# Far scan of a hybrid encoder block: which slot each ScalarE, VectorE and TensorE job stands in

### What does this kernel compute?

```python
logit_w = w0 + jnp.tanh(xw) @ w_up
w = jnp.exp(-LOG_DECAY_SCALE * jax.nn.sigmoid(logit_w))
a = jax.nn.sigmoid(a0 + xa @ a_up)
kd = k * (1.0 + (a - 1.0) * k_a)
kk = k * k_k / max(norm(k * k_k), NORM_EPS)          # per head
...
def step(state, inp):
    sa = jnp.einsum('bhvk,bhk->bhv', state, kk_t)
    state = (state * w_t[:, :, None, :] - sa[..., None] * (kk_t * a_t)[:, :, None, :]
             + v_t[..., None] * k_t[:, :, None, :])
    return state, jnp.einsum('bhvk,bhk->bhv', state, r_t)
```

### What was edited?

Nothing that is computed changes; the arithmetic, the tiles and their number stay, and the decay scan and its logits are issued in two halves. What moves:

- TensorE: `HALVES` places the 9 halves of a step differently over the slots (0, 1, 1, 2, 3, 3, 4, 5, 5 in place of 0, 0, 1, 2, 3, 4, 4, 5, 5); `turn_vb` goes from slot 1 to slot 0, `scores(k + 1)` from the end of slot 3 to right behind `level_x` of slot 4.
- VectorE: `decayed(k + 1)` goes from slot 2 to slot 3, behind that slot's mask; `low_n` from the start of slot 0 to slot 1; in slot 5 the first mask of the next step stands ahead of the masking of the scores; the shifts, the decay scan (now two halves, in slots 0 and 1), the mixed keys and the removal get new slots; `ready` is signalled before `removal`, which is a slot later.
- ScalarE: a slot's jobs are divided into those ahead of the level's copies (`early`: the evictions of the projection and the rates) and those behind (`late`: all others); `turn_v` is in slot 0, `turn_b` in slot 1 and `turn_k` in slot 3, behind `run_x`.

```diff
@@ -366,11 +367,14 @@
             return 6 * one + SMALL.index((kind, n))
 
         HALVES = [(at + LV * step, gap) for step in range(PER_SEG) for at, gap in
-                  ((0, 0), (0, 1), (1, 0), (2, 0), (3, 0), (4, 0), (4, 1), (5, 0), (5, 1))]
-        RAW_AT = [HALVES[2 * j + 1][0] + 1 for j in range(NS)]
-        SMALL = [("lora", 0), ("lora", 1), ("lora", 2), ("lora", 3), ("norm", 0), ("norm", 1)]
-        LORA_AT, NORM_AT, BACK_AT = (4, 5, 7, 8), 9, 13
-        LAST_SLOT = {s: 13 if s < FAR else 18 for s in range(NSEG)}
+                  ((0, 0), (1, 0), (1, 1), (2, 0), (3, 0), (3, 1), (4, 0), (5, 0), (5, 1))]
+        RAW_AT = [HALVES[2 * j + 1][0] + 1 for j in range(NS - 1)] + [13]
+        SHIFT_AT = (2, 4, 4, 6, 7, 8, 10, 12, 13)
+        SMALL = [("lora", 0), ("lora", 2), ("norm", 0), ("lora", 1), ("lora", 3), ("norm", 1)]
+        LORA_AT, NORM_AT, BACK_AT = (4, 7, 5, 8), (6, 9), 13
+        TANH_AT, SQUARE_AT, SCAN_AT, MIX_AT = 3, (5, 5, 7, 8), (6, 7), 10
+        SPLIT_AT, SPLIT_LO_AT, LOG_AT, ROOT_AT, KEYS_AT = 5, 9, 11, 12, 13
+        LAST_SLOT = {s: KEYS_AT + 1 if s < FAR else 18 for s in range(NSEG)}
 
 
...
-            def piece(s, i):
-                if i == NORM_AT and s + 1 < NSET:
-                    split_lora(s + 1)
+            def early(s, i):
                 if s == FAR and R_AT - 2 <= i < R_AT - 2 + HP:
                     split_r(i - R_AT + 2)
                 if i in RAW_AT or R_AT < i <= R_AT + HP:
@@ -500,36 +502,46 @@
                     else:
                         dst, mu = dest(F_V, s)[:, h, :], h * NPC + MU_V
                     copy(dst, proj[n % 2][:, 1:OWN + 1], raw_full, rest[:, mu:mu + 1])
-                if i == RAW_AT[0] + 1:
+                if i - 1 in LORA_AT:
+                    rates(s, LORA_AT.index(i - 1))
+                if s == FAR and BACK_AT < i <= BACK_AT + HP:
+                    rates(FAR + 1, i - BACK_AT - 1)
+
+            def late(s, i):
+                if i == SPLIT_AT and s + 1 < NSET:
+                    split_lora(s + 1)
+                if i == TANH_AT:
                     act.wait_ge(shifted, NS * s + 1)
                     own.link(nc.scalar.activation(wa[0:64, :], wa[0:64, :], ACT.Tanh))
                     copy(xwa_hi[:, :], wa[:, :], xwa_hi_done)
-                if i - 1 in RAW_AT[1:1 + HP]:
-                    h = RAW_AT.index(i - 1) - 1
-                    act.wait_ge(shifted, NS * s + h + 2)
-                    nc.scalar.activation(norm_of(s)[:, h, :], K[:, h, :], ACT.Square,
-                                         scale=chan[:, h * NPC + K_K:h * NPC + K_K + 1]).then_inc(sq_done, 1)
-                if i - 1 in LORA_AT:
-                    rates(s, LORA_AT.index(i - 1))
-                if i == LORA_AT[2] + 2:
-                    decay_logits(s)
-                if i == LORA_AT[3] + 2:
+                if i - 1 == LORA_AT[0]:
+                    decay_logits(s, slice(0, 2))
+                if i - 1 == LORA_AT[2]:
+                    decay_logits(s, slice(2, 4))
+                for h in range(HP):
+                    if i == SQUARE_AT[h]:
+                        act.wait_ge(shifted, NS * s + h + 2)
+                        nc.scalar.activation(norm_of(s)[:, h, :], K[:, h, :], ACT.Square,
+                                             scale=chan[:, h * NPC + K_K:h * NPC + K_K + 1]).then_inc(sq_done, 1)
+                if i == MIX_AT:
                     mixed_rates(s)
-                if i == NORM_AT + 3:
+                if i == LOG_AT:
                     act.wait_ge(floored, 2 * s + 2)
-                    own.inc(nc.scalar.activation(norm_of(s), norm_of(s), ACT.Ln))
-                if i == NORM_AT + 4:
-                    own.wait(own.n)
+                    nc.scalar.activation(norm_of(s), norm_of(s), ACT.Ln).then_inc(logged, 1)
+                if i == ROOT_AT:
+                    act.wait_ge(logged, s + 1)
                     nc.scalar.activation(norm_of(s), norm_of(s), ACT.Exp, scale=-0.5).then_inc(unit_done, 1)
-                if s == FAR and BACK_AT < i <= BACK_AT + HP:
-                    rates(FAR + 1, i - BACK_AT - 1)
                 if s == FAR and i == BACK_AT + HP + 1:
-                    decay_logits(FAR + 1)
+                    decay_logits(FAR + 1, slice(0, 4))
                     mixed_rates(FAR + 1)
 
-            def beside(slot):
+            def before_level(slot):
                 for s, i in pieces(slot):
-                    piece(s, i)
+                    early(s, i)
+
+            def behind_level(slot):
+                for s, i in pieces(slot):
+                    late(s, i)
 
             def run_x(k, x):
                 act.wait_ge(sx_done, 2 * k + x + 1)
...
                 for e, hs in enumerate(HEADS):
                     copy(Z[k % 2][hs, :, 1 - e], ring[0][hs], vt_left)
+
+            def turn_b(k):
                 for e, hs in enumerate(HEADS):
                     copy(KB[k % 2][hs, :, e], ring[1][hs], bt_left)
 
@@ -583,30 +597,37 @@
             for slot in range(AHEAD):
                 if slot + W_AHEAD < NS:
                     split_w(slot + W_AHEAD)
-                beside(slot)
+                before_level(slot)
+                behind_level(slot)
             act.wait_ge(zeroed, N_ZERO)
             decays(0)
             for k in range(NSTEP):
                 more = k + 1 < NSTEP
                 for l in range(LV):
-                    beside(AHEAD + LV * k + l)
+                    slot = AHEAD + LV * k + l
+                    before_level(slot)
                     level(k, l)
                     if l == 0:
+                        behind_level(slot)
                         if k:
                             run_x(k - 1, 0)
+                        turn_v(k)
+                        continue
+                    if k and l == 1:
+                        run_u(k - 1, 0)
                     if l == 1:
-                        if k:
-                            run_u(k - 1, 0)
-                        turn_vb(k)
-                    if l == 2:
-                        turn_k(k)
+                        turn_b(k)
                     if more and l == 2:
                         decays(k + 1)
                     if k and l == 3:
                         run_x(k - 1, 1)
+                    if l == 3:
+                        turn_k(k)
                     if k and l == 4:
                         run_u(k - 1, 1)
-            beside(AHEAD + LV * NSTEP)
+                    behind_level(slot)
+            before_level(AHEAD + LV * NSTEP)
+            behind_level(AHEAD + LV * NSTEP)
             for x in range(2):
                 run_x(NSTEP - 1, x)
                 run_u(NSTEP - 1, x)
@@ -633,13 +654,15 @@
             def flat(t):
                 return t.rearrange("p h t -> p (h t)")
 
-            def decay_sums(one):
-
-                dve.wait_ge(sg_done, one + 1)
+            def decay_sums(one, part):
+
+                dve.wait_ge(sg_done, 2 * one + part + 1)
                 backward = slice(None, None, -1) if one == FAR + 1 else slice(None)
+                heads = slice(0, 4) if one == FAR + 1 else slice(2 * part, 2 * part + 2)
+                n = (heads.stop - heads.start) * OWN
                 own.link(nc.vector.tensor_tensor_scan(
-                    out=flat(dest(F_CUM, one))[:, backward], data0=keep[:, :],
-                    data1=flat(sg[:, :, :])[:, backward], initial=0.0, op0=ALU.mult, op1=ALU.add))
+                    out=flat(dest(F_CUM, one)[:, heads])[:, backward], data0=keep[:, 0:n],
+                    data1=flat(sg[:, heads, :])[:, backward], initial=0.0, op0=ALU.mult, op1=ALU.add))
 
             def mixed_keys(one):
 
@@ -651,18 +674,31 @@
                 own.link(nc.vector.scalar_tensor_tensor(out=dest(F_B, one), in0=rate[:, :, :], scalar=1.0,
                                                         in1=dest(F_KK, min(one, FAR)), op0=ALU.add, op1=ALU.mult))
 
+            def floors(s, q):
+                m = small_index(s, q, "norm")
+                dve.wait_ge(sm_done, m + 1)
+
+                own.link(nc.vector.tensor_scalar(flat(norm_of(s)[:, 2 * q:2 * q + 2, :]), small[:, :], NORM_EPS ** 2, None,
+                                                 ALU.max))
+                nc.vector.sem_inc(sm_read, 1)
+                nc.vector.sem_inc(floored, 1)
+
             def piece(s, i):
                 n = NS * s
-                if i == NORM_AT and s + 1 < NSET:
+                for j in range(NS):
+                    if i == SHIFT_AT[j]:
+                        name, h = SHARED[j]
+                        if name == "wa":
+                            shift(n + j, wa[:, :], MU_WA)
+                        elif name == "k":
+                            shift(n + j, K[:, h, :], h * NPC + MU_K)
+                        else:
+                            shift(n + j, dest(F_V, s)[:, h, :], h * NPC + MU_V)
+                if i == SPLIT_LO_AT and s + 1 < NSET:
                     split_lora(s + 1)
```

(80 more changed lines are left out.)

### What did one profiled run look like?

How to read it: one execution, slowest core, us unless ns; L and a number is a source line. 1 busy time by engine, 2 the same in 40 slices (tenths; PEclk the granted TensorE clock), 3 DMA queues, 4 the chain that set the end, 5 groups by cost and what they waited for, 6 DMA issues and landing times. The chain is left out here.

```text
span 1005.6 us, 33111 instructions; the slowest of 8 cores (994.0 to 1005.6 us)
## 1 busy us (share of the span) xinstructions
PE 840.8 (84%) x14872; PEld 672.6 (67%) x14872; DVE 613.2 (61%) x974; ACT 572.8 (57%) x1048; POOL 1.8 (0%) x15
## 2 busy tenths in 40 slices
PE   2559788987978888888888876699887779999996
PEld 2547566866766777777777765578776447777774
DVE  4955537566485575585576675565663666565554
ACT  7756467566656656756765774265442754444442
POOL 0000000000000000000000000000000000000000
PEclk9679889998988989989999978799998979999999
DMA  9980101010010010010000200531020738555631
GB/s 275 324 241 25 42 12 45 3 34 25 3 55 3 3 54 3 13 45 3 13 4 3 86 2 2 175 114 45 3 87 4 200 120 317 201 189 193 217 114 42
DMA packets 20092, 83.93 MB, mean 83 GB/s; under 512 B 3136, under 2 KB 3776, under 8 KB 15600
## 3 DMA queue, kind: packets, MB, share of 16 engines
q1 hardware_dynamic: 19952, 81.82, 24.7%
HBM read 74.42 MB, written 7.39 MB: 81 GB/s over the span
## 5 line engine op out<-in xcount | busy, mean ns | idle before, releaser
L866 PE MATMUL far_proj<-all_hT,far_w_hi 128*128 128x258 f16 x1216 | 226.6, 288 | 15.8 <-DVE far_w_lo L793 9.4
L866 PE MATMUL far_proj<-all_hT,far_w_lo 128*128 128x258 f16 x608 | 173.2, 285 | 0.0
L441 ACT ACTIVATE far_GV<-far_pg 128x512 f16<-128x512 f32 x154 | 84.2, 596 | 125.9 <-PE far_pg L277 125.7
L866 PEld LDWEIGHTS far_proj<-all_hT,far_w_hi 128*128 128x128 f16 x1216 | 113.0, 102 | 43.6 <-DVE far_w_lo L793 9.6
L778 DVE TENSOR_TENSOR far_X<-far_pg,far_maskL 128x512 f16<-128x512 f32 x70 | 48.2, 689 | 104.3 <-PE far_pg L277 104.0
L866 PEld LDWEIGHTS far_proj<-all_hT,far_w_lo 128*128 128x128 f16 x608 | 61.7, 102 | 11.8
L277 PE MATMUL far_pg<-far_X,far_GV 64*64 64x64 f16 x1120 | 31.3, 197 | 35.4 <-DVE far_X L778 35.4
L277 PEld LDWEIGHTS far_pg<-far_X,far_GV 64*64 64x64 f16 x1120 | 23.9, 110 | 51.0 <-issue 51.0
L733 DVE TENSOR_TENSOR far_QX<-all_arrays,far_E 64x512 f32<-64x512 f32 x28 | 19.2, 687 | 57.4 <-ACT far_E L547 56.9
L2076 ACT ACTIVATE ffn_sig<-ffn_g 128x256 f32<-128x256 f32 x22 | 8.4, 383 | 72.3 <-PE ffn_u L2140 72.3
L277 PEld LDWEIGHTS far_pg<-far_GV,far_Nh 64*64 64x64 f16 x1344 | 38.4, 118 | 16.7 <-issue 14.1
(11 more groups left out here) (324 smaller groups left out, 2295.6 us busy)
## 6 DMA issues: line engine op xcount, KB each, us to landing
all_arrays<-w_in SPq DMA_DIRECT2D x23, 512.0 KB, 6.8
n_x<-x SPq DMA_DIRECT2D x16, 512.0 KB, 6.7
all_ffn_st_gu<-w_gu SPq DMA_DIRECT2D x8, 1024.0 KB, 5.1
all_arrays<-w_gu SPq DMA_DIRECT2D x7, 1024.0 KB, 4.9
ffn_st_gu<-w_gu SPq DMA_DIRECT2D x7, 1024.0 KB, 4.9
s_hT<-n_hT SPq DMA_DIRECT2D x6, 1032.0 KB, 8.8
all_hT<-s_hT SPq DMA_DIRECT2D x6, 1032.0 KB, 4.9
all_ffn_st_d<-w_down SPq DMA_DIRECT2D x8, 512.0 KB, 5.7
```

Source lines behind the costliest of these rows:

```text
L441: nc.scalar.activation(dst, src, ACT.Copy, scale=scale).then_inc(sem, 1)
L866: ins = nc.tensor.matmul(proj[n % 2][:, 0:SEGW], w[:, place, k, :], hT[s % 2][:, h, k, :], start=(k == 0 and t == 0), stop=(k == KT - 1 an ...
```

### How long did it take before?

| what | value |
|---|---|
| time, median of 3 runs | 1007.13 us (lowest 1006.54) |
| the profiled execution's own time | 1007.39 us |
| span of its slowest core (core 0) | 1005.6 us |
| spans of all cores | 994.0 to 1005.6 us |
| busy: TensorE, VectorE, ScalarE | 840.8, 613.2, 572.8 us |
| mean granted TensorE clock of core 0 | 0.913 |

### Did it help?

Change in run time: -7.0%.

| | before | after |
|---|---|---|
| time, median | 1006.84 us (4 runs) | 936.26 us (4 runs, 935.79 to 937.08) |
| ratio, 95% interval | | 0.9302 (0.9284 to 0.932) |
| spans of the cores | 994.0 to 1005.6 us | 924.5 to 934.0 us |
| mean granted TensorE clock of the slowest core | 0.913 | 0.947 |

The kernel is 7.0% faster, 70.6 us; 979 us was predicted, with 963 us as the lower end.

What follows compares the result with a forecast made beforehand. The prediction took TensorE to set the far loop's pace. Some 45 us of waits removed and 17 us added gave 1007 - 45 + 17 = 979 us, with a range of 963 to 1001 us.

Steps and rivals of the forecast that it cites:

- nearly all of the 31.8 us should go: Far loop, slot 3: TensorE's 13 waits for the mask far_X nearly vanish with the decayed queries behind the mask.
- three quarters of the 19.8 us: Far loop, step's start: TensorE's 8 waits for far_R shrink by 15 us as shifts and scan leave slot 5.
- 1 us per step, 13 us: Far loop, slot 4: scores right behind level_x wait for ScalarE's copies of turn_k, adding 13 us.
- 4 us of others: Far loop: shorter slots leave ScalarE less time for copies of far_GV; waits for far_Z of 4.7 us may grow, 4 us more.
- the granted clock does not argue against a busier TensorE: Far loop: clock was 0.99 in the busiest stretch, 0.88 in the loop, so no loss was counted; no size given.
- the bound of 59 us: Far loop of some 470 us: TensorE is busy 87.47 of 100 us, so about 12.5%, near 59 us, can be gained.

Runs made afterwards that it cites:

- the slot 3 part alone: Kernel before with decayed queries behind slot 3's mask, scores behind level_x of slot 4, one projection half moved to slot 3: ratio 0.9556, 962 us.

### Why was the prediction wrong?

The forecast was 979 us, 28 us less than before, made of 45 us of waits removed and 17 us of new ones. The time fell by 70.6 us to 936.26 us. The direction and the cause of the largest wait were right; the size was not, since the clock's gain had no term.

- **The main cause of the gain** is the wait of TensorE for the mask of slot 3, together with the half clock behind it. VectorE ran the decayed queries of the next step, for which it stood more than 4 us for ScalarE's exponential, ahead of a mask of 0.68 us that TensorE needed. Moving the queries behind the mask, with the scores and one projection half to match, took the kernel before to a ratio of 0.9556 alone, 45 us. Putting the queries alone back into the changed kernel cost 31 us. They were not moved alone in the kernel before.
- **Step "nearly all of the 31.8 us should go": right.** Between 160 and 640 us the waits for the mask went from 31.8 us in 13 to 1.1 us in one.
- **Step "three quarters of the 19.8 us" for the residual's difference: right in kind, too small.** 1.5 us are left. One job of VectorE moved behind it in the kernel before, the mixed keys of 1.23 us, gave a ratio of 0.9837. In the changed kernel the same job can go back at no measurable cost (936.88 us), so it is not this job in itself that far_R waits for; the other moves off VectorE's last slot make enough room, and which of them does was not tried.
- **Step "1 us per step, 13 us" for scores that wait for the turned keys' copies, and 4 us of others: too large.** The wait for these copies is 3.5 us in six. TensorE's idle time in the loop fell from 62.1 to 20.0 us; the two waits above made up 49.3 us of the 62.1 us there, so the new ones come to about 7 us in place of 17 us.
- **Step "the granted clock does not argue against a busier TensorE": this is the step that failed.** It read the clock of 0.88 in the loop and of 0.99 in the busiest stretch, and used them only to rule out a loss; the bound of 59 us on what the loop could give also took TensorE's busy time as fixed. The rows held a gain: the loop ran at 0.91 because TensorE was at 1.2 GHz for 3.4 or 6.8 us beside twelve of the 13 long mask waits, beside all five long waits for far_R and once at the start. The clock went to 0.99, the half clock time from 77.8 to 10.2 us, and TensorE's busy time for nearly the same matmuls (8839 and 8861 in the loop) from 386.9 to 361.5 us. These 25.5 us had no term in the sum. With 20 matmuls put into the mask wait of the kernel before, and nothing else changed, the loop became 9.7 to 18.8 us shorter on the six cores whose clock was otherwise undisturbed: the standing still costs its own time and this on top.
- **The sum by what was measured**, on the slowest cores of the two profiled executions: 42.1 us of idle time and 25.5 us of clock in the loop, 4.8 us behind it, 0.7 us lost ahead of it; with the roundings this is the 71.6 us between the spans of 1005.6 and 934.0 us. Of the 43 us by which the forecast was off, the clock is 25.5 us, the new waits 10 us and the two removed waits 4 us; some 3 us are open. With the clock's term the forecast would have been about 953 us, still too long.

The Trainium skill, "TensorE: Matmul & The Clock Gate", section "Terms", states the penalty of a throttled clock as the throttled time times the share of pulses withheld. By that rule the 67.6 us less at half clock are an estimate of 34 us; the trace agrees in kind and shows less, 25.5 us of busy time, 0.38 us for each us at half clock. With the 20 matmuls in the mask wait it was 14.6 us of loop for 43 us at half clock on the mean of six cores, 0.34. A matmul of the scores took 311 ns at half clock and 218 ns at full, 1.4 times and not twice, so part of its time did not follow the clock; why was not measured.

### What carries over to other kernels?

Read the granted clock next to every wait of TensorE that comes back in a loop: its price is the wait and the stretch at half clock that often stands beside it, here 25.5 us on 42.1 us of idle time on the slowest cores, and 20.5 on 44.4 us on the mean of the eight. Not every wait brings one, so count the stretches. In a queue that is executed in order, put the short job that the busiest engine waits for ahead of any job whose own input is late, even if that job is next in the plan: here ScalarE's late exponential then no longer reached TensorE. And when one job's place seems to be the cause, try it in both kernels: the mixed keys gained 16 us in the one and nothing in the other.

### What did the runs show of the hardware?

- In the kernel before, 17 of the 18 stretches at half clock in the loop stood beside waits of TensorE of 2.5 to 3.2 us: in the step shown it stood for 2.5 of 3.5 us, and the clock fell about a microsecond after it had begun to work again. Not every such wait has one: with the slot 3 part alone, five waits of 2.9 to 3.1 us for the residual's difference stood in the loop, at 215, 277, 339, 402 and 465 us; a stretch at half clock followed the last three and not the first two. No rule for which is drawn here.
- Another, steady level of the clock was seen with the filler matmuls: 0.81 for over 100 us on two of the four cores of one die, while core 1 of the other die stayed at 1.00 in the same stretch. It hid most of a gain of some 15 us in the time of the slowest core. With the slot 3 part alone, and no filler, the profiled execution had it too, on two cores of each die from 756 us on.
- In the kernel after, TensorE stood once for 3.0 us in the middle of one level's matmuls, with no semaphore that the profile shows ("issue"), and one of the two stretches at half clock lies at it. What held it was not found.
